# Hymba layer on eight cores: rounding last in each step, first units and x in pieces, token norms from rows of x

## The chip, the cores and the metric

The kernel runs on the 8 cores of one Trainium2 chip. Each core computes 64 tokens of the output and, for them, the keys and states of the tokens before. The time is that of the slowest core in microseconds of device time. Each core has TensorE (PE), VectorE (DVE), ScalarE (ACT), GpSimd (POOL) and SyncE (SP), which here only issues transfers.

## The reference, cut to what matters

One layer for 512 tokens of width 2048, in float32:

```python
h = _rms_norm(x, g_pre)
proj = einsum('bld,df->blf', h, w_in)
c_q, c_kv, k_rope, gate_mla, u_ssm, gate_ssm = split(proj)
mla_out = _mla(c_q, c_kv, k_rope, positions, ...)      # 8 heads, causal
ssm_out = _s5(u_ssm, ...)                              # 64 groups of 16 channels, 64 complex states
mixed = concatenate([mla_out * silu(gate_mla), ssm_out * silu(gate_ssm)])
return x + _rms_norm(einsum('blf,fd->bld', mixed, w_out), g_post)
```

`_rms_norm(x, g)` is `x * rsqrt(mean(x*x) + 1e-6) * g`. The factor of a token, `rsqrt(...)`, is the same for all channels, so the kernel multiplies it in after the products with `w_in`.

## The kernel before

**Data.** `x_cols` holds x transposed, 16 tiles (k) of 128 channels by 512 tokens. The weights are cut into units of 128 x 2048 float32 (1 MiB), fetched in their order of use, which PHASE1 and PHASE2 list by hand:

```python
PHASE1 = ("u0", "u1", "qa", "u2", "qb", "u3", "gm0a", "u4", "gm0b", "u5", "gm1a", "u6", "gm1b", "u7", "ckva", "ckvb",
          "ckvc")
```

u0 to u7 (one unit each) are the state space input, 128 channels by all 512 tokens, accumulated over 16 k. qa and qb, gm0a to gm1b (two units each) are halves of own blocks: 512 columns for the core's 64 tokens. ckva to ckvc are the latent keys and values. Unit numbers are u0 = 0, u1 = 1, qa = 2 and 3, u2 = 4, qb = 5 and 6, u3 = 7, gm0a = 8 and 9, u4 = 10, gm0b = 11 and 12, u5 = 13, gm1a = 14 and 15, u6 = 16, gm1b = 17 and 18, u7 = 19. There are six ring buffers in `w_raw` and one separate one, `past_raw`, for u2. SP asks for the units in order, and each waits for `w_used` of the unit whose buffer it takes: unit 7 waits for u0, 8 for u1, 10 for unit 3, 13 (u5) for u3, 16 (u6) for u4, 19 (u7) for u5, the two units of gm1b for those of gm0b.

**Two parts of float32.** For the u tiles and ckv a product is three matmuls of the rounded type fp32r: high by high, high by low, low by high (`three`, L472 to L474). ACT makes the high part of a unit (`round_unit`, L462), DVE the low part (`remainder`, L468), which it writes over the raw unit. Three buffers hold high parts. ACT makes the high part of x with the gain g_pre (L539), DVE the low part (L1012). The own blocks take the raw unit in plain float32 (`rows`, L1255).

**Start.** u0 and u1 are computed together, four k at a time, into banks 0 and 1. ACT squares each x tile (L544), DVE adds 11 of them (L1021) and POOL 5 (L839). Before the last four k TensorE sums over the channels with a matrix of ones (`token_norms`, L1244 to L1248); ACT takes roots (L559), DVE reciprocals (L1035); the results are `inv_row` (per token along the free axis) and `inv_col` (per token by partition). Only then may u0 and u1 be evacuated.

**Steps.** Behind each element of PHASE1 every engine does what tables name for it. TensorE: the element, then chunk_inputs(C_AFTER) (L1306), own_transpose (L1282), transpose_weights (T_AFTER, L1294). ACT: store_u (u tile to memory), rounding of the units in ROUND_AFTER, own_use, mats_evac, load_u2 (the tile back in another order, 8 transfers). DVE: u_evac (L1044), remainder of the units in ROUND_AFTER, chunk_weights_imag (W_AFTER, L735 to L738), chunks (C_AFTER, L1078 to L1087), own_evac (L1063). POOL makes the powers of the states and its half of the chunk weights. chunk_inputs(b) writes bank 7 and so waits for `hist_ready` of chunks(b - 1), for the evacuated transposes (`mats_ready`) and for `u2_in`. ROUND_AFTER puts u3's rounding behind u1, u4's behind qa, u5's behind u3, u6's behind u4, u7's behind u5, ckva's behind gm1a, ckvb's behind u6, ckvc's behind u7.

Of the kernel before, what the change touches and what calls it, by code (L numbers as in the profile page):

```python
# [13 lines left out]
P = 128  # L14
CORES = 8
SEQ = 512
D = 2048
# [75 lines left out]
APART = (1, 3, 5, 7, 9)  # L93
MAIN = tuple(k for k in range(KT) if k not in APART)


# [44 lines left out]
U2_AFTER = {"u1": (0, 1), "u4": (2,), "gm0b": (3,), "u5": (4,), "gm1a": (5,), "u6": (6,), "u7": (7,)}  # L141
# [3 lines left out]
for _w in SPLIT[HRING:]:  # L145
    ROUND_AFTER.setdefault(KIND[max(HI_BEFORE[_w], RAW_BEFORE[_w], last("u1"))], []).append(_w)
O_AFTER = {"u3": 0, "u5": 1, "ckva": 2}
OWN_BANK = (2, 3, 2, 3, 2)
# [5 lines left out]
def hybrid_layer(nc, a, out):  # L154
    ctx = ExitStack()
    with ctx:
# [82 lines left out]
        squares = sb("squares", [P, 2, SEQ], F32, early)  # L239
        sq_sum = sb("sq_sum", [P, SEQ], F32, early)  # L240

        sq_apart = u_own.rearrange("p b n -> p (b n)")
        sq_own = sb("sq_own", [P, 2 * OWN], F32, early)
# [61 lines left out]
        ctxt = probs[:, 0:2]  # L305
        glu_v = y_raw.rearrange("p b n -> p (b n)")
# [31 lines left out]
        S.x_sq = sem("x_sq")  # L338
        S.own_sq = sem("own_sq")
        S.sum_dve = sem("sum_dve")  # L340
        S.sum_pool = sem("sum_pool")
# [79 lines left out]
        S.c_ready = sem("c_ready")  # L421
        w_in = [sem(f"w_in{s}") for s in range(SLOTS)]
# [28 lines left out]
        def arrived(engine, w):  # L451
            engine.wait_ge(w_in[RAW_SLOT[w]], 16 * LOADS[w])

        def lo_ready(pe, w):
            pe.wait_ge(S.lo_dve, NTH[w] + 1)
# [8 lines left out]
        def remainder(v, w):  # L464

            v.wait_ge(S.hi_done, NTH[w] + 1)
            n = size(w)
            v.tensor_tensor(lo(w)[:, 0:n], raw(w)[:, 0:n], hi(w)[:, 0:n].bitcast(F32), ALU.subtract  # L468
                            ).then_inc(S.lo_dve, 1)
# [6 lines left out]
        def square(k):  # L476

            n = (APART if k in APART else MAIN).index(k)
            return (own_ev if k in APART else squares)[:, n % 2], n
# [12 lines left out]
        def _(sp):  # L492
# [20 lines left out]
            load_unit(0)  # L513
            sp.dma_start(consts[:, 0:C_MASK], a["consts"][:, 0:C_MASK]).then_inc(S.consts_in, 16)
            for k in range(8):
                sp.dma_start(x_cols[:, 2 * k:2 * k + 2], a["x_cols"][:, 2 * k:2 * k + 2]).then_inc(x_in[k], 16)
                if k == 0:
                    load_unit(1)
                if k == 3:
                    sp.dma_start(pos[:, :], a["positions"]).then_inc(S.pos_in, 16)  # L520
                    sp.dma_start(braw[:, :, :, :], a["ssm_b"]).then_inc(S.b_in, 16)
            sp.dma_start(consts[:, C_MASK:C_COLS], a["consts"][:, C_MASK:C_COLS]).then_inc(S.table_in, 16)
            for w in range(2, UNITS):
                load_unit(w)
# [7 lines left out]
        def _(act):  # L532
            round_unit(act, 0)
            act.wait_ge(S.consts_in, 16)
            act.activation(prm[:, R_STEP], consts[:, C_STEP:C_STEP + PAIRS], ACT.Exp).then_inc(S.step_done, 1)
            for k in range(KT):
                if k % 2 == 0:
                    act.wait_ge(x_in[k // 2], 16)
                act.activation(h_hi[:, k], x_cols[:, k], ACT.Copy, scale=g_pre[:, k:k + 1]).then_inc(S.xhi_done, 1)  # L539
                place_, n = square(k)  # L540
                if n >= 2:

                    act.wait_ge(S.sum_pool if k in APART else S.sum_dve, n - 1)
                act.activation(place_, x_cols[:, k], ACT.Square).then_inc(S.x_sq, 1)  # L544
                if k == 1:
                    round_unit(act, 1)
                if k == 4:
# [3 lines left out]
                if k == 10:  # L551
                    act.wait_ge(S.angle_ready, 1)
                    act.activation(prm[:, R_S], prm[:, R_R], ACT.Sin).then_inc(S.trig_done, 1)
                    act.activation(prm[:, R_C], prm[:, R_M], ACT.Sin).then_inc(S.trig_done, 1)
            round_unit(act, SPLIT[2])

            act.wait_ge(S.const_done, 2)
            act.wait_ge(S.stat_done, 2)
            act.activation(inv_row[:, :], ps[:, 6], ACT.Sqrt, bias=eps[:, :], scale=1.0 / D).then_inc(S.rms_done, 1)  # L559
            act.activation(inv_col[:, :], ps[:, 7, 0:TT + 1], ACT.Sqrt, bias=eps[:, :], scale=1.0 / D  # L560
                           ).then_inc(S.rms_done, 1)
# [19 lines left out]
            act.activation(cos.rearrange("p t f -> p (t f)"), ang[:, 3], ACT.Sin).then_inc(S.rope_trig, 1)  # L581
            def store_u(b):
# [21 lines left out]
            for e in PHASE1[1:]:  # L604
                if e[0] == "u":
                    store_u(int(e[1:]))
                for w in ROUND_AFTER.get(e, ()):
                    round_unit(act, w)
                if e in O_AFTER:
                    own_use(O_AFTER[e])  # L610
                if e in T_AFTER:
# [6 lines left out]
                if e == "u7":  # L618
                    act.wait_ge(S.qsum_done, 1)
                    act.activation(q_inv, ps[:, 4, 256:256 + OWN], ACT.Sqrt, bias=eps[:, :], scale=1.0 / QR  # L620
                                   ).then_inc(S.q_root, 1)

# [189 lines left out]
        def _(pool):  # L812
# [19 lines left out]
            def add_square(k):  # L832
                place_, n = square(k)
                pool.wait_ge(S.x_sq, k + 1)
                if n == 0:
                    pool.tensor_copy(sq_apart, place_).then_inc(S.sum_pool, 1)
                else:
# [782 lines left out]
```

## Time and profile before

| | us |
|---|---|
| median of 3 runs | 360.72 |
| lowest, highest | 360.39, 367.08 |
| the profiled execution | 362.41 |
| its span on the slowest core (7) | 360.9 |
| spans of the eight cores | 352.2 to 360.9 |
| TensorE busy on core 7 | 297.0 |
| DVE, ACT, POOL busy | 166.6, 94.8, 137.0 |
| moved by DMA | 75.09 MB |

All figures are of one execution on core 7 unless another is named. A time in a row is counted from the start of the span. PE is TensorE's matmuls, PEclk the granted clock of TensorE as a share of 2.4 GHz, so 0.5 is the lower level of 1.2 GHz. The chain of waits follows the last instruction back to what released it.

### The profile page before, as it was taken

To read this page: it belongs to the slowest core of one execution; us is meant where nothing else is said; L and a number is where in the kernel's file an instruction comes from. 1 tells how busy PE (TensorE), PEld (TensorE's weight loads), DVE (VectorE), ACT (ScalarE), POOL (GpSimd) and SP (SyncE) were. 2 spreads that over 40 slices of the span, in tenths; PEclk is the share of its full clock that TensorE was granted. 3 is DMA by queue.
4 is the path that set the end of the run, shared out by engine and by line. 5 is a ranking of instruction groups with operands and counts; after the bars stand their busy time and mean duration, and the time that the engine had idled before them with its cause. 6 is when DMAs were issued, how large, how long until landed. Compare 5 with 4: busy or idle time off the path is not lost.

```text
span 360.9 us, 5119 instructions; the slowest of 8 cores (352.2 to 360.9 us)
## 1 busy us (share of the span) xinstructions
PE 297.0 (82%) x1728; PEld 199.8 (55%) x1728; DVE 166.6 (46%) x278; ACT 94.8 (26%) x147; POOL 137.0 (38%) x186
## 2 busy tenths in 40 slices
PE   0268699999981992894999998799888999999980
PEld 0146486676841870771879998547385334383320
DVE  0579964332507714937504177148882341010033
ACT  0779623020303104203102311802021431320032
POOL 0588787997530674415004060078830000000011
PEclk9999969999997897699699999999978879998996
DMA  6999919694748129309404404999999999999402
GB/s 173 288 315 318 297 47 296 225 260 116 293 131 277 32 66 294 70 8 270 110 0 150 144 3 146 277 324 323 312 318 326 304 306 331 311 331 301 172 0 58
DMA packets 44297, 75.09 MB, mean 208 GB/s; under 512 B 10736, under 2 KB 10864, under 8 KB 44016
## 3 DMA queue, kind: packets, MB, share of 16 engines
q1 hardware_dynamic: 33600, 68.47, 60.2%
q10 hardware_dynamic: 10672, 6.30, 6.6%
q8 instruction: 14, 0.23, 0.3%
q14 instruction: 11, 0.09, 0.1%
HBM read 72.14 MB, written 2.62 MB: 207 GB/s over the span
## 4 chain that ended last, share of the span: by engine, by line
PE 67%; issue 8%; DMA 8%; ACT 7%; DVE 5%; POOL 2%; ACTq 1%; DVEq 0%; POOLq 0%; SPq 0%
PE ps L1255 19%; PE ps L472 7%; PE ps L473 7%; PE ps L474 7%; DMA w_raw<-in_units 6%; ACT w_hi L462 2%; PE ps L1490 2%; PE ps L1453 2%; PE ps L1362 2%; PE ps L1306 2%; DMA u_scratch<-ev 2%; PE ps L1294 2%; PE ps L1436 2%; PE ps L1324 2%; PE ps L1325 2%
## 5 line engine op out<-in xcount | busy, mean ns | idle before, releaser
L472 PE MATMUL ps<-h_hi,w_hi 128*128 128x512 f32 x128 | 54.4, 425 | 19.8 <-DVE x_lo L1012 19.1
L473 PE MATMUL ps<-x_lo,w_hi 128*128 128x512 f32 x128 | 52.8, 412 | 0.0
L468 DVE TENSOR_TENSOR w_lo<-w_raw,w_hi 128x2048 fp32r<-128x2048 f32 (+2 forms) x10 | 25.2, 2519 | 44.9 <-ACT w_hi L462 44.9
L474 PE MATMUL ps<-h_hi,w_lo 128*128 128x512 f32 x112 | 45.9, 410 | 0.0
L472 PEld LDWEIGHTS ps<-h_hi,w_hi 128*128 128x128 f32 x128 | 25.5, 199 | 30.3 <-issue 25.0
L462 ACT ACTIVATE w_hi<-w_raw 128x2048 fp32r<-128x2048 f32 (+2 forms) x10 | 18.3, 1827 | 86.9 <-DMA w_raw<-in_units 48.6
L803 POOL TENSOR_TENSOR sall<-sall,g_post 64x512 f32<-64x512 f32 x2 | 2.5, 1262 | 86.3 <-DVE sall L1202 86.3
L1306 PE MATMUL ps<-u,mats 128*64 128x64 f32 x256 | 11.7, 259 | 22.1 <-DVE own_st L1080 22.1
L1255 PE MATMUL ps<-w_raw,h_own 128*64 128x512 f32 x128 | 29.0, 598 | 0.0
L473 PEld LDWEIGHTS ps<-x_lo,w_hi 128*128 128x128 f32 x128 | 25.6, 200 | 5.4
L735 POOL TENSOR_TENSOR cw<-powers,bbar 128x512 f32<-128x512 f32 x10 | 12.1, 1212 | 40.4 <-PE ps L1294 40.2
L474 PEld LDWEIGHTS ps<-h_hi,w_lo 128*128 128x128 f32 x112 | 22.3, 199 | 5.6
L1306 PEld LDWEIGHTS ps<-u,mats 128*64 128x64 f32 x256 | 10.5, 170 | 26.4 <-issue 26.4
L1324 PE MATMUL ps<-w_hi,h_hi 128*128 128x320 f32 x64 | 20.1, 314 | 0.0
L1325 PE MATMUL ps<-w_lo,h_hi 128*128 128x320 f32 x64 | 19.8, 309 | 0.0
L1326 PE MATMUL ps<-w_hi,x_lo 128*128 128x320 f32 x64 | 19.8, 309 | 0.0
L1044 DVE TENSOR_TENSOR ev<-ps,inv_row 128x512 f32<-128x512 f32 x8 | 5.5, 690 | 27.3 <-PE ps L474 27.1
L738 POOL TENSOR_TENSOR cw<-cw,tmp 128x512 f32<-128x512 f32 x10 | 16.9, 1694 | 1.4
L1255 PEld LDWEIGHTS ps<-w_raw,h_own 128*64 128x64 f32 x128 | 8.6, 136 | 16.0 <-issue 16.0
L1012 DVE SCALAR_TENSOR_TENSOR x_lo<-x_raw,consts,h_hi 128x512 fp32r<-128x512 f32 x16 | 14.4, 913 | 3.6 <-ACT squares L544 3.1
L1255 PE MATMUL ps<-w_raw,y_t 128*64 128x512 f32 x48 | 13.7, 722 | 0.0
L1202 DVE TENSOR_TENSOR sall<-ps,sall 64x512 f32<-64x512 f32 x4 | 2.7, 683 | 22.6 <-ACT sall L706 22.6
(244 smaller groups left out, 564.8 us busy)
## 6 DMA issues: line engine op xcount, KB each, us to landing
w_raw<-in_units SPq DMA_DIRECT2D x39, 1024.0 KB, 9.0
w_whole<-in_units SPq DMA_DIRECT2D x9, 1024.0 KB, 18.4
more_raw<-in_units SPq DMA_DIRECT2D x5, 1024.0 KB, 21.3
x_raw<-in_x_cols SPq DMA_DIRECT2D x8, 512.0 KB, 15.8
past_raw<-in_units SPq DMA_DIRECT2D x3, 1024.0 KB, 20.2
u_scratch<-ev ACTq DMA_DIRECT2D x8, 256.0 KB, 6.3
u<-u_scratch ACTq DMA_DIRECT2D x64, 32.0 KB, 3.4
c_bd<-in_ssm_c ACTq DMA_DIRECT2D x1, 1024.0 KB, 10.2
```

What stands on the lines that cost most here:

```text
L462: act.activation(hi(w)[:, 0:n], raw(w)[:, 0:n], ACT.Copy).then_inc(S.hi_done, 1)
L468: v.tensor_tensor(lo(w)[:, 0:n], raw(w)[:, 0:n], hi(w)[:, 0:n].bitcast(F32), ALU.subtract).then_inc(S.lo_dve, 1)
L472: pe.matmul(o, s_hi, m_hi, start=start, stop=False)
L473: pe.matmul(o, s_hi, m_lo, start=False, stop=False)
L474: return pe.matmul(o, s_lo, m_hi, start=False, stop=stop)
L738: engine.tensor_tensor(c, c, t, ALU.add if ri else ALU.subtract).then_inc(step, 1)
L1012: v.scalar_tensor_tensor(h_lo[:, k], x_cols[:, k], g_pre[:, k:k + 1], h_hi[:, k].bitcast(F32), ALU.mult, ALU.subtract).then_inc(S.xlo_done, 1)
L1255: mm = pe.matmul(ps[half, bank], x[:, k0 + k], raw(w)[:, 512 * k:512 * k + 512], start=start and k < 2, stop=stop and k >= 2)
L1306: m = pe.matmul(ps[64 * h:64 * h + 64, 7, NQ * k:NQ * k + NQ], mats[:, k, 64 * h:64 * h + 64], u2[:, b % 2, 2 * (k // 2) + h], start=True, ...
L1324: pe.matmul(o, h_hi[:, k, tok], hi(w)[:, cols], start=k == 0, stop=False)
L1325: pe.matmul(o, h_hi[:, k, tok], lo(w)[:, cols], start=False, stop=False)
L1326: mm = pe.matmul(o, h_lo[:, k, tok], hi(w)[:, cols], start=False, stop=k == KT - 1)
```

## The change

1. **Rounding last.** In each step ACT rounds after own_use, mats_evac and load_u2 instead of before them, and DVE's remainder comes after chunks, own_evac and chunk_weights_imag, in that order. u4's rounding moves from behind qa to behind qb.
2. **Pieces.** Units 0 and 1 and x come in four groups: piece of unit 0 (256 KB), two k of x, piece of unit 1, two k of x. They are rounded by pieces. Ahead of them comes only an 80 KB part of the constants; the identity and the rest come before unit 4. `pos` and `braw` come behind x.
3. **Norms from rows.** The host adds `x_rows`, x by tokens, in 8 parts of 128 x 1024 (512 KB each, 4 MiB more to load). They are fetched after unit 7 and before unit 8, into five places that are free then; parts 5 to 7 wait for the squares of parts 0 to 2. ACT squares each with a running sum; DVE adds the two halves; the root and the reciprocal are taken on four columns. DVE puts the factors on the diagonal of a 128 x 512 matrix, and TensorE multiplies it by ones: that is `inv_row`. This happens ahead of k = 8 of u3. The squares on ACT and the sums on DVE and POOL go.
4. **Banks.** u2 and u3 accumulate in banks 3 and 4, so that u0 to u3 need no evacuation before the norms. The own blocks q and gm0 both use bank 2, so gm0a waits for own_evac(0); own_transpose(0) moves from behind u3 to behind u4. mats_evac(0) and the loads of u2 for tiles 0 and 1 move to the step of u3 on ACT.

```diff
-U2_AFTER = {"u1": (0, 1), "u4": (2,), "gm0b": (3,), "u5": (4,), "gm1a": (5,), "u6": (6,), "u7": (7,)}
+NORMS_AT = 8
+U2_AFTER = {"u4": (2,), "gm0b": (3,), "u5": (4,), "gm1a": (5,), "u6": (6,), "u7": (7,)}
...
-O_AFTER = {"u3": 0, "u5": 1, "ckva": 2}
-OWN_BANK = (2, 3, 2, 3, 2)
+O_AFTER = {"u4": 0, "u5": 1, "ckva": 2}
+OWN_BANK = (2, 2, 3, 3, 2)
+U_BANK = (0, 1, 3, 4, 0, 1, 0, 1)
+ROW_PARTS = 2 * TT
+ROW_BUFS = 5
...
+            def load_rows(i):
+                if i >= ROW_BUFS:
+                    sp.wait_ge(S.rows_sq, i - ROW_BUFS + 1)
+                sp.dma_start(x_rows[i % ROW_BUFS], a["x_rows"][i]).then_inc(rows_in[i % ROW_BUFS], 16)
+
+            sp.dma_start(consts[:, C_FREQ:C_MASK], a["consts"][:, C_FREQ:C_MASK]).then_inc(S.consts_in, 16)
+            for g in range(4):
+                load_piece(0, g)
+                load_x(2 * g)
+                load_piece(1, g)
+                load_x(2 * g + 1)
+            sp.dma_start(pos[:, :], a["positions"]).then_inc(S.pos_in, 16)
+            sp.dma_start(braw[:, :, :, :], a["ssm_b"]).then_inc(S.b_in, 16)
             for w in range(2, UNITS):
+                if w == FIRST["u2"]:
+                    sp.dma_start(consts[:, 0:C_FREQ], a["consts"][:, 0:C_FREQ]).then_inc(S.rest_in, 16)
+                if w == FIRST["gm0a"]:
+                    for i in range(ROW_PARTS):
+                        load_rows(i)
+                    sp.dma_start(consts[:, C_MASK:C_COLS], a["consts"][:, C_MASK:C_COLS]).then_inc(S.table_in, 16)
                 load_unit(w)
...
@@ ACT, behind the sines of the rotary angles
+            for w in ROUND_AFTER["u1"]:
+                round_unit(act, w)
+
+            for i in range(ROW_PARTS):
+                act.wait_ge(rows_in[i % ROW_BUFS], 16 * (i // ROW_BUFS + 1))
+                act.activation(x_rows[i % ROW_BUFS], x_rows[i % ROW_BUFS], ACT.Square, accum_out=row_sums[:, i:i + 1]
+                               ).then_inc(S.rows_sq, 1)
+            act.wait_ge(S.rows_sum, 1)
+            act.activation(inv_col[:, 0:TT], inv_col[:, 0:TT], ACT.Sqrt, bias=eps[:, :], scale=1.0 / D
+                           ).then_inc(S.rows_root, 1)
+            act.wait_ge(S.stat_done, 2)
+            act.activation(inv_row[:, :], ps[:, 6], ACT.Copy).then_inc(S.rms_done, 1)
...
@@ ACT, steps
-            for e in PHASE1[1:]:
-                if e[0] == "u":
+            for e in PHASE1[2:]:
+                if e == "u3":
+                    mats_evac(0)
+                    for b in range(2):
+                        load_u2(b)
+                        store_u(b + 2)
+                elif e[0] == "u" and e != "u2":
                     store_u(int(e[1:]))
-                for w in ROUND_AFTER.get(e, ()):
-                    round_unit(act, w)
...
+                for w in ROUND_AFTER.get(e, ()):
+                    round_unit(act, w)
@@ DVE, steps
-                for w in ROUND_AFTER.get(e, ()):
-                    remainder(v, w)
-                if e in W_AFTER:
-                    chunk_weights_imag(v, W_AFTER[e])
                 if e in C_AFTER:
                     chunks(C_AFTER[e])
                 if e[:-1] in OWN_BLOCKS and e[-1] == "b":
                     own_evac(OWN_BLOCKS.index(e[:-1]))
+                if e in W_AFTER:
+                    chunk_weights_imag(v, W_AFTER[e])
+                for w in ROUND_AFTER.get(e, ()):
+                    remainder(v, w)
@@ TensorE
+                    if b == 3 and k == NORMS_AT:
+                        token_norms()
...
             def token_norms():
 
                 pe.wait_ge(S.const_done, 2)
-                pe.wait_ge(S.sum_dve, len(MAIN) + 1)
-                pe.matmul(ps[:, 6], ones[:, :], sq_sum[:, :], start=True, stop=True).then_inc(S.stat_done, 1)
-                for t in range(TT):
-                    pe.matmul(ps[:, 7, t:t + 1], sq_sum[:, P * t:P * t + P], ones[:, 0:1], start=True, stop=True)
-                pe.wait_ge(S.own_sq, 2)
-                pe.matmul(ps[:, 7, TT:TT + 1], sq_own[:, :], ones[:, 0:1], start=True, stop=True).then_inc(S.stat_done, 1)
+                pe.wait_ge(S.diag_done, TT)
+                pe.matmul(ps[:, 6], ones[:, :], diag, start=True, stop=True).then_inc(S.stat_done, 1)
+                pe.wait_ge(S.diag_done, TT + 2)
+                pe.matmul(ps[:, 7, 0:1], diag_own, ones[:, 0:1], start=True, stop=True).then_inc(S.stat_done, 1)
```

## Rows read from the trace of the kernel before

**Rows 1.** Span and mean granted clock of a core, from the view of cores.
```profile
core 7: 360.9 us, clock 0.922
```

**Rows 2.** Windows of core 7, then core 0; columns in the first line.
```profile
core 7: us, PE busy (x) PEld busy (x) DVE busy (x) ACT busy (x) POOL busy (x), PEclk, DMA share, GB/s
84.00:101.30 17.30, 17.30 (x84) 12.18 (x82) 5.99 (x6) 3.16 (x4) 9.35 (x13) 1.00 0.61 198
101.30:133.00 31.70, 22.68 (x187) 17.00 (x186) 15.40 (x24) 4.00 (x5) 13.94 (x23) 0.89 0.44 128
193.00:223.00 30.00, 29.63 (x231) 29.12 (x230) 15.24 (x41) 4.36 (x6) 7.47 (x7) 1.00 0.29 96
...
84.00:101.30 17.30, 17.30 (x108) 11.88 (x106) 6.44 (x6) 3.16 (x4) 14.64 (x17) 1.00 0.68 217
```

**Rows 3.** Waits of TensorE from 0 to 230 us: total, times, longest.
```profile
PE ps L1306 <- DVE own_st L1080: 22.1, 3, 9.0
PE ps L472 <- DVE x_lo L1012: 19.1, 4, 15.6
PE ps L1244 <- DVE sq_sum L1024: 3.1, 1, 3.1
```

**Rows 4.** Timelines of DVE (first three) and ACT: start, length, instruction, idle before.
```profile
101.76 0.69 DVE L1044 TENSOR_TENSOR ev<-ps,inv_row 128x512 f32<-128x512 f32 x1 [2.49 <-PE ps L474]
...
110.66 2.29 DVE L468 TENSOR_TENSOR w_lo<-w_raw,w_hi 128x2048 fp32r<-128x2048 f32 x1 [8.08 <-ACT w_hi L462]
...
114.87 1.15 DVE L1078 TENSOR_TENSOR folded<-ps,fold 128x448 f32<-128x448 f32 x2
...
108.65 1.91 ACT L462 ACTIVATE w_hi<-w_raw 128x2048 fp32r<-128x2048 f32 x1 [13.50 <-DMA w_raw<-in_units]
```

**Rows 5.** Timeline of TensorE: chunk_inputs(1).
```profile
116.30 1.97 PE L1306 MATMUL ps<-u,mats 128*64 128x64 f32 x32 [9.02 <-DVE own_st L1080]
```

**Rows 6.** The chain that ended last: start, share of time, what.
```profile
48.86 0.43 PE ps L474
...
54.35 3.58 PE ps L1255 x16
...
73.49 0.44 PE ps L472
...
84.89 0.84 PE ps L1282 x8
85.72 0.88 PE ps L1294 x8
...
101.66 6.85 DMA w_raw<-in_units
...
188.43 0.24 PE ps L474
...
208.11 1.08 PE ps L1306 x32
```

**Rows 7.** Timeline of ACT: its waits for units, and a table load.
```profile
9.02 1.28 ACT L462 ACT_TABLE_LOAD   x1 [9.02 <-DMA w_raw<-in_units]
...
16.61 1.91 ACT L462 ACTIVATE w_hi<-w_raw 128x2048 fp32r<-128x2048 f32 x1 [0.83 <-DMA w_raw<-in_units]
...
41.47 1.91 ACT L462 ACTIVATE w_hi<-past_raw 128x2048 fp32r<-128x2048 f32 x1 [1.00 <-DMA past_raw<-in_units]
46.60 1.28 ACT L559 ACT_TABLE_LOAD   x1 [3.22 <-PE ps L1248]
```

**Rows 8.** Instructions on the tile of x: ns least, median, most; first and last start.
```profile
L539 ACT ACTIVATE h_hi<-x_raw,consts x16: 707/710/724, 13.4 to 39.0; 128x512 fp32r<-128x512 f32 x16
L1012 DVE SCALAR_TENSOR_TENSOR x_lo<-x_raw,consts,h_hi x16: 737/742/1772, 14.7 to 41.0; 128x512 fp32r<-128x512 f32 x16
L544 ACT ACTIVATE squares<-x_raw x11: 614/617/637, 14.0 to 39.8; 128x512 f32<-128x512 f32 x11
```

**Rows 9.** Timeline of POOL: the end of chunk_weights(0).
```profile
70.09 1.27 POOL L738 TENSOR_TENSOR cw<-cw,tmp 128x512 f32<-128x512 f32 x1
```

**Rows 10.** DMA issues: line, count, KB each, median us to landing.
```profile
x_raw<-in_x_cols SPq DMA_DIRECT2D x8, 512.0 KB, 15.8
```

## What the change will do to the time

> **What bounds the kernel now.** I read the spans of all cores first [rows 1]: the slowest is core 7 with 360.9 us. The profiled run took 362.41 us, so 1.5 us lie outside the span, and the median of the runs shown is 360.72, 1.7 below the profiled run. Sums below are made against the span of 360.9; the median is taken to move by the same amount.
>
> Next the engines' busy time by stages [rows 2]. From 84 to 101 us TensorE is busy without a gap at a granted clock of 1.00 (2.4 GHz) and the DMA share is 0.61. In the next stage TensorE has holes, the mean clock is 0.89, and the DMA share 0.44: neither is the limit. Two more stages to 193 us look the same. From 193 to 223 TensorE is full again. What follows is PHASE2 with its weights.
>
> TensorE's waits [rows 3] name the holes: 22.1 us in three waits at chunk_inputs for DVE's `own_st`, 19.1 us for `h_lo` at the start, 3.1 us for the sum of squares. The timelines of DVE and ACT around the first of the three [rows 4] show the mechanism. Unit 16 (u6) is requested when u4 has been used; it lands at 108.65. ACT's rounding waits for it, DVE's remainder waits for ACT (8.08 us idle), and behind that remainder stand chunk_weights_imag and chunks(0), whose `hist_ready` chunk_inputs(1) needs. Yet u6 itself is wanted only some 40 us later. TensorE sits idle 9.02 us [rows 5].
>
> **The three stalls in PHASE1.** The change puts the rounding last in each step, on ACT and DVE, and chunks ahead of chunk_weights_imag. In the first case DVE then does chunks(0) right after u_evac(4), from 102.7 on; its part up to `hist_ready` took 1.4 us (114.87 to 116.30), the folds behind it as much again, so it is done by 105.6, ahead of gm0b's end at 107.3 (116.30 less the wait of 9.02). A rounding still blocks what comes behind it, now the next step's work. I went through it: its price is a DVE held until about 11 us after the unit was requested (7 to land, 1.9 ACT, 2.3 DVE [rows 4]), then 2.9 us of chunks; the chunk_inputs that needs these comes after a whole u tile of 11.4 us, with 3 us or more to spare. The tightest is chunks(4), 1.7 us ahead of chunk_inputs(5). POOL's weights follow the transposes by 4 us and are early too. So all 22.1 us go. With them goes the low clock after each: the chunk_inputs after a stall takes 1.97 us [rows 5], against 1.08 for one without [rows 6], 0.9 us each or 2.7; the eight transposes behind it suffer like it, 2.7 for three, and the query sum and the head of a u tile 0.7: 6.1 us in all. At least the 2.7 is certain, so this term has bounds of 2.7 and 6.1.
>
> From the end of u3 (84.88) to the end of u7 (188.67) [rows 6] are 103.8 us, so after the change 103.8 - 22.1 - 6.1 = **75.6 us**. As a cross-check by elements [rows 6]: four own half blocks of 3.6, four u tiles of 11.4 (73.49 to 84.89), six chunk_inputs of 1.1, and seven sets of transposes, two own_transposes and a query sum of about 1.0 each are 76.6.
>
> **The start, by DMA.** The whole time to 43 us DMA is the clock, and the change adds bytes to it. I build a landing line: unit 0, small constants (174 KB), x0 and unit 1 had landed at 16.6, 2.67 MiB; with x1 to x7, `braw`, table, units 2, 3 and unit 4 it is 10.05 MiB at 41.47 (each landing is where ACT's wait for it ended [rows 7]). That is 3.37 us per MiB. After the change the order is 80 KB of constants, six MiB of pieces and x, then `braw`, units 2, 3, the rest of the constants, unit 4 (9.68 MiB: lands at 40.2), units 5, 6 (47), unit 7 (50.3), the eight row parts of 0.5 MiB (63.8), table, units 8, 9 (71.8), unit 10 = u4 (75.2), 11, 12 (82), 13 = u5 (85.4).
>
> TensorE starts when x0 has landed: 0.84 MiB, a little less than unit 0 at 9.02 [rows 7], say 8.5, plus 0.71 ACT and 0.74 DVE [rows 8] and hops, about 10.2 instead of 15.6 [rows 3]. x comes in groups 5.3 us apart and ACT (3.7 us a group) and DVE (3.9) keep up, now that the squares (0.62 each on ACT [rows 8], about as much on DVE and more on POOL) are gone. TensorE runs the first 24 matmuls at the low level of 1.2 GHz (0.43 each [rows 6]) to about 22, then 72 at 0.235 (a 48th of 11.4): u1 ends at about 39, against 54.36 (57.94 less 3.58). qa (3.6) ends at 42.5. **But u2 waits for its unit:** 40.2 + 1.91 + 2.35 and hops = 44.8. So of the 15 us won here only 57.9 - 44.8 = 13.1 come through. u2 to 56.3, qb to 59.9, u3's first half to 65.6.
>
> **The norms.** What is removed is 3.1 us of wait [rows 3] and about 3 us of matmuls between u0/u1 groups. What is added is a chain behind the last row part: 63.8, ACT square of 1024 columns (between 0.62 for 512 [rows 8] and 1.91 for 2048 columns [rows 7], taken 1.05, plus 0.2 for its sum), a reduce of 0.3, the square root with its table load of 1.28 [rows 7] and 0.3, a reciprocal of 0.3, and four DVE products of 128 columns (nearest row 0.74 for 512 [rows 8], so 0 to 3.0 for four; taken 0.9): 68.3. TensorE is at k = 8 of u3 at 65.6, so it **waits 2.7 us**, then 1.2 us for the wide matmul and 0.5 for the other, then 24 matmuls, 5.7: u3 ends at 75.7. I add 0.3 for a clock that may be low after these waits; a whole u tile at the low clock would be 9 us more, a bound. Below, if the row parts land 3 us sooner, the wait is gone. **u3 ends at 76.0, 8.9 us earlier.**
>
> The banks: with banks 3 and 4 for u2 and u3, `ps` 0 and 1 may stay unread until inv_row is there; nothing waits for u_evac(0) before u4. own_block(1) shares bank 2 and waits for own_evac(0), ready at about 73.6 against 76.7. u4 needs unit 10 rounded: 75.2 + 4.3 = 79.5, against TensorE's 80.3. POOL gets its sines about 2 us earlier and no longer adds squares or waits for `stat_done`, so its tables come some 2 us sooner. TensorE wants the first nine us sooner; they stood 14 us ahead of T(0) (71.4 [rows 9] against 85.7 [rows 6]), which leaves 6 to 7.
>
> A page bears on the landing line. On this trace a core gets 3.37 us per MiB, 311 GB/s, while all eight load. The Trainium skill ("HBM Reference", Specifications) gives about 358 GB/s per core with both cores of a pair streaming. By that the rows would land near 57.6, no wait for norms or for u2 would be left, and the end would be about 5 us earlier, 318.5, an estimate. The trace's rate decides here.
>
> **Sum.** 8.9 up to u3, and (22.1 + 6.1) up to u7: 37.1 us. After u7 nothing of the change lies on the path: the loads of PHASE2 wait for buffers that ckva to ckvc free, and shift with them. 360.9 - 37.1 = 323.8 for the span, 360.72 - 37.1 = **323.5** for the median.
>
> **Rivals.**
> - **A part of the stalls stays** (0.13). A rounding still stands ahead of the next step's chunks, and ACT issues 8 loads of u2 before it. For it: the margins of 1.7 to 3 us. Against: a u tile of 11.4 us in between. Half of 28.2 back: 337.5; the cases reach from 330 to 346.
> - **Faster than 318** (0.05): the landing line is pessimistic and TensorE alone bounds up to u7.
> - **The chip holds its clock down** (0.03). TensorE would be dense from 45 to 186 us where it now pauses. If the granted clock were 0.81 from 76 to 186, that is 110 x 3/13 = 25 us: 349. Against it: core 0 and core 7, of either die, at 1.00 in their dense stretches at the same time [rows 2]. The Trainium skill ("TensorE: Matmul & The Clock Gate", part 1) has a limiter that takes a die to 13/16 once three of its cores run dense matmuls. By that rule the time is this 349; the trace disagrees so far, with granted 1.00 on both dies.
> - **The row copy comes late; slower than before** (0.03). Parts 5 to 7 wait for buffers. If each were fetched alone, at the x transfers' median of 15.8 us from issue to landing [rows 10], or at 18, they would land 47 to 54 us after 54, norms at 105 to 112, and u3 ends 37 to 44 us later than I say: 361 to 368. From a delay of 44 us on, the kernel is slower by 2%. Against it: the three buffers they wait for are squared by 57, before the parts ahead have landed, so the requests overlap.
> - **It does not do what it says** (0.02): DVE's own_st chain late for another cause, 355 to 360.
>
> **How the numbers follow.** The likeliest case has 0.74 and reaches from 318 (all DMA waits hidden) to 330 (2 us more at each of three waits). To hold 8 in 10, the range takes in the near half of the first rival: 317 to 336. Two per cent, 7.2 us, is about what a measurement can tell. Faster by more: 0.74 + 0.13 + 0.05 + 0.03 = 0.95. Same: 0.03. Slower: 0.02.
>
> **What would show it.** In the profile after: TensorE's wait for `own_st` gone and chunk_inputs at 1.08 us; first matmul near 10; u2 waiting for `past_lo` near 44.8, a new wait of some 2 us; a wait in the middle of u3 for the diagonal, until about 68; u3 ending at 76, u7 at 151.6, the stretch from there to the end as long as before, 172.2 us (360.9 - 188.7). It would be wrong if DMA moved less than 300 GB/s before 70 us, if DVE showed waits for ACT's `w_hi` just ahead of chunks with TensorE idle beside them, or if the clock were below 0.95 between 76 and 150.

## The result, and the profile after

The changed kernel took 340.67 and 341.49 us in its two undisturbed executions, against 360.39 to 361.95 before: a ratio of 0.9448, 95% interval 0.939 to 0.9505, some 20 us. Its median of 349.34 us (340.67 to 372.02) holds two executions in which cores of a die ran at a lower clock; here and below the ratios and comparisons leave such executions and cores out. The forecast was 323.5 us, range 317 to 336: the sign was right, a little over half of the gain came.

The view of cores, after; the line answers to [rows 1]. The slowest is now core 0.

```profile
core 0: 340.0 us, clock 0.928
```

TensorE's waits on core 0, 0 to 230 us, after (total, times, longest); they answer to [rows 3]. The profile names a tile by its allocation, which later uses share: `u_own` is here the place of the diagonal, `pow_t` that of q_sq, ACT's square of q.

```profile
PE ps L480 <- DVE x_lo L1038: 10.8, 1, 10.8
PE ps L480 <- DVE past_lo L476: 6.1, 1, 6.1
PE ps L1337 <- DMA u<-u_scratch: 4.6, 1, 4.6
PE ps L1378 <- ACT pow_t L651: 4.5, 1, 4.5
PE ps L1276 <- DVE u_own L1111: 2.6, 1, 2.6
```

Three things are to be seen. The 22.1 us for `own_st` are gone. The start is as forecast in kind: one wait for x (10.8, forecast 10.2), one for u2's unit (6.1, forecast 2.3), one for the diagonal (2.6, forecast 2.7). And two waits stand there that the forecast did not have: chunk_inputs(0) for the load of u2 (L1337), and the query sum for ACT's q_sq (L1378).

TensorE's timeline on core 0 around them, after; the first and last chunk_inputs lines answer to [rows 5].

```profile
97.77 1.98 PE L1337 MATMUL ps<-u,mats 128*64 128x64 f32 x32 [4.59 <-DMA u<-u_scratch]
99.68 1.97 PE L1313 MATMUL ps<-consts,own_ev 128*128 128x64 f32 x8
101.44 1.92 PE L1325 MATMUL ps<-consts,cw 128*128 128x128 f32 x8
103.28 5.27 PE L1285 MATMUL ps<-w_raw,h_own 128*64 128x512 f32 x16
108.39 1.10 PE L1337 MATMUL ps<-u,mats 128*64 128x64 f32 x32
...
153.52 1.94 PE L1378 MATMUL ps<-pow_t,ones 128*128 128x64 f32 x8 [4.47 <-ACT pow_t L651]
```

On core 0 both waits cost more than their length. Behind the first, chunk_inputs take 1.98 us and not 1.10, and gm0b's 16 matmuls 5.27 where a half block took 3.58 [rows 6]. The windows of core 0, after, columns as in [rows 2]:

```profile
76.00:92.00 16.00, 16.00 (x74) 11.05 (x73) 7.73 (x8) 2.90 (x3) 10.94 (x11) 1.00 0.99 292
...
45.00:58.00 13.00, 12.93 (x50) 10.18 (x50) 7.20 (x11) 6.78 (x12) 10.86 (x17) 0.86 0.96 316
...
168.00:200.00 32.00, 31.49 (x269) 30.93 (x265) 15.91 (x36) 6.59 (x9) 9.32 (x8) 1.00 0.37 116
```

```profile
97.70:103.20 5.50, 5.43 (x48) 5.09 (x48) 4.41 (x7) 1.85 (x3) 0.00 (x0) 0.50 0.78 258
103.20:108.50 5.30, 5.30 (x21) 1.69 (x22) 5.09 (x6) 1.65 (x3) 3.81 (x3) 0.68 0.27 59
108.50:112.00 3.50, 3.50 (x50) 3.13 (x47) 2.85 (x3) 2.00 (x3) 1.28 (x1) 1.00 0.86 216
```

The first fence has the stretch ahead of the wait (clock full, DMA share 0.99), u2's tile and the dense stretch of PHASE2. The second has what follows the wait: granted 0.50 (1.2 GHz), then 0.68 in the mean of gm0b, and full again from 108.5. It is not so behind every wait. From the start of chunk_inputs(0) to that of chunk_inputs(1) it takes 6.5 us on core 7, which did not wait, and as much on cores 2, 3 and 6 after waits of 0.5 to 1.9 us; it takes 8.1 on cores 1 and 4 after 2.4 and 2.6, 9.7 on core 5 after 2.9, and 10.6 on core 0.

The account of the slowest core, before (core 7) and after (core 0), in the three stretches of the forecast:

| stretch | before | after | change | forecast |
|---|---|---|---|---|
| to the end of u3 | 84.9 | 77.3 | -7.6 | -8.9 |
| end of u3 to end of u7 | 103.8 | 90.5 | -13.3 | -28.2 |
| end of u7 to the end | 172.2 | 172.2 | 0 | 0 |

So 14.9 of the 16.2 us between 323.8 and 340.0 are missing in the middle. The rows give them: two waits, 4.6 + 4.5 = 9.1; and the low clock behind them, 0.9 for chunk_inputs, 1.7 for the transposes, 1.6 to 1.7 for gm0b, 0.9 for the query sum, and 1.1 for u7, whose tile took 12.5 us (155.22 to 167.75) instead of 11.4. That is 15.3. Where neither wait is left the stretch takes 75.1 (e3 below), 0.5 less than forecast, and 75.1 + 15.3 = 90.4.

**Where the first wait comes from.** ACT's timeline on core 0, after:

```profile
71.75 0.60 ACT L609 ACTIVATE inv_row<-ps 128x512 f32<-128x512 f32 x1 [5.45 <-PE ps L1278]
...
73.48 1.14 ACTq L614 DMA_DIRECT2D u_scratch<-ev  x2
76.07 1.92 ACT L470 ACTIVATE w_hi<-w_raw 128x2048 fp32r<-128x2048 f32 x1 [3.66 <-DMA w_raw<-in_units]
77.89 1.09 ACT L583 ACTIVATE mats<-ps 128x512 f32<-128x512 f32 x2
80.91 8.13 ACTq L623 DMA_DIRECT2D u<-u_scratch  x8
89.12 1.01 ACTq L614 DMA_DIRECT2D u_scratch<-ev  x1
90.22 4.95 ACTq L623 DMA_DIRECT2D u<-u_scratch  x8
```

and the same work in the kernel before, ACT of core 7:

```profile
60.07 0.97 ACTq L584 DMA_DIRECT2D u_scratch<-ev  x2
...
65.83 9.75 ACTq L593 DMA_DIRECT2D u<-u_scratch  x16
```

The evacuation of u needs `inv_row`. In the kernel before it was ready at 52.2 us, when DVE's reciprocal ended (core 7):

```profile
48.84 3.35 DVE L1035 RECIPROCAL inv_row<-inv_row 128x512 f32<-128x512 f32 x1 [1.75 <-ACT inv_col L560]
```

With norms from the row copy it is there at 72.3, some 20 us later. So u0 and u1 are stored at 73.5 instead of 60.1, and load_u2(0) starts at 80.9 instead of 65.8. There it meets the weight units requested behind u4's: the DMA share is 0.99. The eight issues take 1.0 us each, where all 16 took 0.6 each before, and the last part lands at 97.8, when TensorE has been waiting since 93.2.

The norms are not the only thing that holds this load. The change also put it behind mats_evac(0) on ACT, which waits for the transposes behind u3. On core 0 mats_evac(0) had ended at 79.0 and the load, held by its store, came 1.9 us later. On core 7 it follows mats_evac(0) at once, and there it is early enough:

```profile
78.06 1.08 ACT L583 ACTIVATE mats<-ps 128x512 f32<-128x512 f32 x2 [2.31 <-PE ps L1325]
78.86 4.25 ACTq L623 DMA_DIRECT2D u<-u_scratch  x8
```

Core 7 has a DMA share of 1.03 from 76 to 92 us, its issues take 0.5 us each, and it does not wait. So a full queue alone does not make the wait; what else differs between the two cores was not found. No run moved the load ahead of mats_evac(0).

**Where the second comes from.** ACT around the query sum, first after (core 0), then before (core 7):

```profile
149.02 3.73 ACTq L623 DMA_DIRECT2D u<-u_scratch  x8
152.86 0.42 ACT L651 ACTIVATE pow_t<-q_lat 128x256 f32<-128x256 f32 x1 [8.49 <-issue]
```

```profile
167.93 4.13 ACTq L593 DMA_DIRECT2D u<-u_scratch  x8
172.16 0.42 ACT L617 ACTIVATE pow_t<-q_lat 128x256 f32<-128x256 f32 x1 [6.86 <-issue]
```

q_sq stands behind load_u2(6), which waits for u_store(6) to land. It was as late before. But there TensorE was in the third stall until 171.8 and then had chunk_inputs(5) and its transposes to do, so nobody saw it. Take the stall away, and every core waits 4.0 to 4.7 us for q_sq, most of the 5.2 that this stall had.

### The profile page after: what moved, and what is told of

Same layout as the page of the kernel before. It is cut to its first block, busy times and chain, and to the rows that moved or that the text cites. A ratio compares the mean times of both kernels' runs of the same rounds, so it can differ in the third digit from the quotient of the medians.

```text
span 340.0 us, 5094 instructions; the slowest of 8 cores (325.0 to 340.0 us)
## 1 busy us (share of the span) xinstructions
PE 293.5 (86%) x1720; PEld 197.3 (58%) x1720; DVE 158.1 (47%) x276; ACT 96.2 (28%) x155; POOL 123.6 (36%) x181
## 4 chain that ended last, share of the span: by engine, by line
PE 57%; DMA 14%; ACT 7%; SPq 6%; DVE 6%; issue 5%; ACTq 4%; DVEq 1%
PE ps L1285 19%; DMA past_raw<-in_units 5%; DMA u_scratch<-ev 4%; ACTq L623 4%; DMA u<-u_scratch 3%; PE ps L1355 3%; PE ps L1357 3%; PE ps L1356 3%; PE ps L480 2%; PE ps L481 2%; PE ps L482 2%; PE ps L1482 2%; PE ps L1393 2%; PE ps L1519 2%; DMA ev<-in_x_rows 2%
## 5 line engine op out<-in xcount | busy, mean ns | idle before, releaser
L480 PE MATMUL ps<-h_hi,w_hi 128*128 128x512 f32 x128 | 53.4, 417 | 16.9 <-DVE x_lo L1038 10.8
L481 PE MATMUL ps<-x_lo,w_hi 128*128 128x512 f32 x128 | 52.2, 408 | 0.0
L476 DVE TENSOR_TENSOR w_lo<-w_raw,w_hi 128x2048 fp32r<-128x2048 f32 (+2 forms) x8 | 17.6, 2195 | 38.4 <-ACT w_hi L470 38.4
L839 POOL TENSOR_TENSOR sall<-sall,g_post 64x512 f32<-64x512 f32 x2 | 2.5, 1258 | 84.9 <-DVE sall L1229 84.9
L1285 PE MATMUL ps<-w_raw,h_own 128*64 128x512 f32 x128 | 31.4, 634 | 0.0
L470 ACT ACTIVATE w_hi<-w_raw 128x2048 fp32r<-128x2048 f32 (+2 forms) x8 | 14.4, 1802 | 31.2 <-issue 24.1
L771 POOL TENSOR_TENSOR cw<-powers,bbar 128x512 f32<-128x512 f32 x10 | 13.9, 1392 | 25.1 <-PE ps L1325 24.6
L1355 PE MATMUL ps<-w_hi,h_hi 128*128 128x320 f32 x64 | 20.1, 315 | 0.0
L583 ACT ACTIVATE mats<-ps 128x512 f32<-128x512 f32 x16 | 8.7, 592 | 20.5 <-PE ps L1325 20.5
L774 POOL TENSOR_TENSOR cw<-cw,tmp 128x512 f32<-128x512 f32 x10 | 14.0, 1396 | 1.4
L1038 DVE SCALAR_TENSOR_TENSOR x_lo<-x_raw,consts,h_hi 128x512 fp32r<-128x512 f32 x16 | 11.3, 749 | 6.2 <-ACT h_hi L568 6.2
L1337 PE MATMUL ps<-u,mats 128*64 128x64 f32 x256 | 9.9, 235 | 4.6 <-DMA u<-u_scratch 4.6
L1337 PEld LDWEIGHTS ps<-u,mats 128*64 128x64 f32 x256 | 9.2, 149 | 8.0 <-issue 8.0
```

Of the source, the lines that this page charges most:

```text
L470: act.activation(hi(w)[:, 0:n], raw(w)[:, 0:n], ACT.Copy).then_inc(S.hi_done, 1)
L480: pe.matmul(o, s_hi, m_hi, start=start, stop=False)
L481: pe.matmul(o, s_hi, m_lo, start=False, stop=False)
L771: engine.tensor_tensor(c, powers_view(b, 0), inputs_view(b, ri), ALU.mult).then_inc(step, 1)
L774: engine.tensor_tensor(c, c, t, ALU.add if ri else ALU.subtract).then_inc(step, 1)
L1285: mm = pe.matmul(ps[half, bank], x[:, k0 + k], raw(w)[:, 512 * k:512 * k + 512], start=start and k < 2, stop=stop and k >= 2)
```

## The experiments

My theory after the result (A): the rounding alone brings the gain; the two new waits, with the clock behind them, are what is missing. Rival (B): the new start is what gained. Rival (C): the middle stretch can't be 75.6 us whatever the waits, since units or DVE hold it. (In the expectation of e1 the letter C stands for another: that the order of the steps brings little.) e1 to e4 ran on one chip, each with one or two undisturbed executions, so their ratios are rough.

**e1, the rounding alone.** The kernel before, with the rounding last in each step (u3's kept in its place, since the old start needs it there) and chunks ahead of the weights. ACT's loop is changed likewise; DVE's part:

```diff
@@ DVE
-                for w in ROUND_AFTER.get(e, ()):
-                    remainder(v, w)
-                if e in W_AFTER:
-                    chunk_weights_imag(v, W_AFTER[e])
...
+                if e in W_AFTER:
+                    chunk_weights_imag(v, W_AFTER[e])
+                for w in ROUND_AFTER.get(e, ()):
+                    remainder(v, w)
```

> The kernel before with the first part of the change alone: rounding last in each step (but for u3's, which stays where it was), chunks ahead of chunk_weights_imag. Theory A (the stalls of chunk_inputs go, and what they hid comes up: the query sum then waits for ACT's squares of q, which stand behind eight loads of u2): the three waits for own_st, 22.1 us, and 6.1 us of low clock go, a wait of 4 to 4.5 us at the query sum with some 1.5 us of low clock comes, no wait at chunk_inputs(0); ratio 0.93 to 0.94, about 338 us. Rival B (the missing 15.8 us are all due to the new start and its DMA): no wait at the query sum, ratio 0.92. Rival C (the order of the steps brings little by itself): above 0.97.

Measured: 0.9327 (0.9247 to 0.9407), lowest 338.2 us. TensorE's waits on core 4, its slowest, 0 to 230 us (three of the rows):

```profile
PE ps L472 <- DVE x_lo L1014: 17.7, 4, 14.4
PE ps L1349 <- ACT pow_t L617: 4.1, 1, 4.1
PE ps L1246 <- DVE sq_sum L1026: 3.1, 1, 3.1
```

The old start is there, `own_st` is gone from the list, and the query sum waits 3.4 to 5.6 us on all cores; chunk_inputs(0) waits on no core; a later one, chunk_inputs(2), waits 0.9 on core 3. One part of the change gives all of what the change gives (0.9448, and 0.9337 in e5).

**e2, the new start alone.** The changed kernel with the old order in the steps (the edit of e1 the other way round, on ACT and DVE).

> The changed kernel with the order of before in the steps: rounding ahead, chunks behind chunk_weights_imag. Pieces, norms from rows, banks stay. Theory A: u3 ends 8 us earlier than before, as in the changed kernel; the three waits for own_st are back; the wait of chunk_inputs(0) for its load of u2, 0.5 to 4.6 us, is absorbed by the stall behind it or adds a few us; no wait at the query sum; ratio 0.975 to 0.99. If the start's bytes cost the later steps more than the start wins: ratio 1.0 or above.

Measured: 358.12 us in its one undisturbed execution, against 361.88 to 365.09 for the kernel before on the same chip. That is a ratio of 0.986, about 5 us, as theory A expected (0.975 to 0.99), but a single execution gives no interval. u3 ends at 74.9 to 76.8 us, against 79.0 to 84.9 before, 5.0 us earlier in the mean over the cores; u7 ends 3.6 us earlier. The waits of core 0, 0 to 230 us (two of the rows):

```profile
PE ps L1337 <- DVE own_st L1084: 18.6, 3, 6.9
...
PE ps L1285 <- DVE own_ev L1067: 1.2, 1, 1.2
```

The stalls are back with 18.6 to 20.1 us, and all cores wait 1.2 to 3.4 us at gm0a's rows. The stretch from the first transposes to the end of u7 is 102 to 107 us. chunk_inputs(0) waits for the load of u2 on one core alone, 1.0 us, since TensorE comes later to it. The start alone gains 1.4% where the rounding alone gains 6.7%: B falls.

**e3, q_sq ahead of load_u2(6).** The changed kernel with two statements of ACT exchanged:

```diff
-                for b in U2_AFTER.get(e, ()):
-                    load_u2(b)
                 if e == "u6":
                     act.wait_ge(S.fold_ready, 3)
                     act.activation(q_sq, q_lat[:, :, :], ACT.Square).then_inc(S.q_squared, 1)
+                for b in U2_AFTER.get(e, ()):
+                    load_u2(b)
```

> The changed kernel with ACT's square of q ahead of the loads of u2 for tile 6, nothing else. Theory A: the wait of 4.0 to 4.7 us at the query sum goes on all eight cores, with about 1.3 us of low clock behind it: 5 to 6 us less than the changed kernel, ratio to before about 0.93. If instead chunk_inputs(6) or POOL's tables are next by as much: no gain, the wait only moves.

Measured: 0.908 (0.8952 to 0.9209), lowest 327.59 us, against 0.9337 to 0.9448 for the change on two other chips. The wait is gone on every core, and more is won than the 5 to 6 us expected: from the query sum to the end of u7 it takes 12.2 us on all cores, against 13.8 to 15.3 in the changed kernel, so the low clock behind the wait had cost 2.5 us in the mean and not 1.3. TensorE and ACT of core 0:

```profile
136.16 1.09 PE L1325 MATMUL ps<-consts,cw 128*128 128x128 f32 x8
137.09 1.00 PE L1378 MATMUL ps<-pow_t,ones 128*128 128x64 f32 x8
```

```profile
133.48 0.42 ACT L649 ACTIVATE pow_t<-q_lat 128x256 f32<-128x256 f32 x1
135.34 5.08 ACTq L623 DMA_DIRECT2D u<-u_scratch  x8
```

From the end of u3 to the end of u7 it now takes 75.1 us on core 0, which has neither wait, and 81.9 on core 7, where chunk_inputs(0) waits 3.8. The forecast's 75.6 was the right length for a stretch without waits: C falls.

**e4, the load of u2 ahead of u5's unit.** The changed kernel, with SP holding the request of u5's first unit until tile 0 of u2 has landed:

```diff
+                if w == FIRST["u5"]:
+                    sp.wait_ge(u2_in[0], 16 * L)
                 load_unit(w)
```

> The changed kernel; SP waits for the load of u2 for tile 0 before it asks for unit 13 (u5) and those behind it. Theory A (the eight small loads of u2 for tile 0 are late because they share saturated DMA with units 13 to 15, which are not wanted yet): the issues on ACT take 4 us instead of 8, they land before u4 ends, and the wait of 0.5 to 4.6 us at chunk_inputs(0) is gone on every core with the low clock behind it; the time falls by up to 7 us where that core was the slowest, at least 2. Rival D (they are late because the request itself comes late, after the tile has been stored): the wait stays, and u5 may wait for its unit: no gain or slower.

Measured: 0.9327 (0.9247 to 0.9407), no better than the change. ACT of core 0:

```profile
78.60 3.71 ACTq L625 DMA_DIRECT2D u<-u_scratch  x8
...
91.96 1.91 ACT L470 ACTIVATE w_hi<-w_raw 128x2048 fp32r<-128x2048 f32 x1 [15.08 <-DMA w_raw<-in_units]
```

The issues take 0.46 us each instead of 1.0, and chunk_inputs(0) waits on no core. Nor does it in e6, e8 and e9, which hold another unit, while it waits on 27 of 32 cores in the four traces of kernels with the new start, the rounding last and no hold (the change, e3, e5, e10). So the units requested beside the load make it late enough to be waited for; that its own request comes late (rival D) is not enough by itself. But u5's unit is late now. ACT's rounding waits for it, the evacuations behind it wait, and the later chunk_inputs wait in place of the first, on core 5 for example (waits from 60 to 180 us):

```profile
PE ps L1339 <- ACT mats L585: 2.9, 1, 2.9
```

**e5, the changed kernel once more**, beside e6 to e8 on one chip.

> The changed kernel once more, on the chip and beside the runs of the next three, so that differences of 2 to 3% can be read within one set. Every theory: ratio 0.93 to 0.95; waits of 4 to 4.7 us at the query sum on all cores, of 0 to 4.6 us at chunk_inputs(0).

Measured: 0.9337 (0.9203 to 0.9471), with waits of 0.3 to 3.6 us at chunk_inputs(0) and of 3.6 to 4.9 at the query sum. Both repeat.

**e6, e3 with a later hold.** e3, with gm1a's unit and not u5's held on SP, until both first tiles of u2 have landed.

> The square of q ahead of the loads of u2 for tile 6, and SP waits for the loads of u2 for tiles 0 and 1 before it asks for units 14 and 15 (gm1a), which are used some 30 us later; unit 13 (u5) is no longer held. Theory A: unit 13 is rounded in time, the small loads share DMA with less, the wait at chunk_inputs(0) shrinks to under 1 us on all cores and no new one comes at chunk_inputs(1): ratio 0.895 to 0.905, the span of the slowest core near the forecast 324 to 327. Rival (units 11 to 13 alone already saturate DMA for that long): as the kernel with the query square alone, 0.91.

Measured: 326.86 us at the lowest, but 333.48 and 334.40 in the next two, so no ratio is given, and theory and rival stay open in the time. chunk_inputs(0) waits on no core, but two later ones wait 0.3 to 1.8 (for u2) and 0.8 to 1.0 us (for `mats`) on six cores. The hold was longer than it had to be, which led to e9.

**e7, e1 with q_sq ahead of load_u2(6).** Both halves of the cure on the old start.

> The kernel before with rounding last and with the square of q ahead of the loads of u2 for tile 6; start, norms and banks as before. Theory A (waits behind a stall, not the start, held back the gain): no wait at the query sum, 75 to 77 us from the first transposes to the end of u7; about 331 us, ratio 0.91 to 0.92. What the new start then adds can be read against the next kernels: 6 to 8 us by its own account (first transposes at 77 to 79 instead of 83 to 86). If the new start is worth nothing even so, this kernel is as fast as those with it.

Measured: 0.919 (0.9092 to 0.9287), lowest 332.25 us; no wait at the query sum.

**e8, two of the diagonal's four products on ACT.** e6 with

```diff
+            act.wait_ge(S.inv_done, 1)
+            act.wait_ge(S.rest_in, 16)
+            for t in range(2, TT):
+                act.activation(diag[:, P * t:P * t + P], ident, ACT.Copy, scale=inv_col[:, t:t + 1]
+                               ).then_inc(S.diag_done, 1)
@@ DVE
-            for t in range(TT):
+            for t in range(2):
```

> As the kernel that holds gm1a, with two of the four products for the diagonal on ACT instead of DVE, where they took 0.3 to 1.3 us each beside POOL's work. Theory A: the chain of the norms is last in the middle of u3, so its wait of 1.8 to 4.0 us shrinks by 1 to 2 us and the end by as much, ratio 0.89 to 0.90. Rival (the rows' landing or the low clock is what counts): no change against the kernel that holds gm1a.

It asks why the products took more than the forecast gave them. DVE of core 0, the changed kernel:

```profile
66.39 0.18 DVE L1107 RECIPROCAL inv_col<-inv_col 128x4 f32<-128x4 f32 x1 [1.77 <-ACT inv_col L606]
66.75 3.12 DVE L1111 TENSOR_SCALAR u_own<-consts,inv_col 128x128 f32<-128x128 f32 x4 [0.18 <-DVE inv_col L1107]
```

In e8, core 0, DVE and ACT:

```profile
66.36 1.85 DVE L1119 TENSOR_SCALAR u_own<-consts,inv_col 128x128 f32<-128x128 f32 x2 [0.18 <-DVE inv_col L1115]
```

```profile
66.33 0.69 ACT L614 ACTIVATE u_own<-consts,inv_col 128x128 f32<-128x128 f32 x2 [0.43 <-DVE inv_col L1115]
```

The chain is 1.3 us shorter, and u3's transposes begin at 73.5 to 76.9 us instead of 76.5 to 80.2 in e6. The time does not follow as far as these few executions tell: 327.28 us at the lowest and then 332.20, against 326.86 and 333.48 in e6. On four cores a wait of 2.7 to 3.5 us for `own_st` has come at chunk_inputs(2): on core 0 ACT's rounding of the held unit starts only at 110.05, and DVE's remainder and chunks stand behind it.

**e9 to e11, what the new start is worth.** All on one chip, with more executions each. e10 is e3 again, e11 is e7 again: they differ by the new start alone. e9 is e3 with the request of gm1a's unit held until the first tile of u2 has landed, and no longer:

```diff
+                if w == FIRST["gm1a"]:
+                    sp.wait_ge(u2_in[0], 16 * L)
                 load_unit(w)
```

> The changed kernel with q_sq ahead of load_u2(6), and the request of the unit of gm1a held back on SP until the first tile of u2 has landed (in the run before it waited for the second too). Theory (the wait at chunk_inputs(0) is the load of u2 behind a full queue of weight units): chunk_inputs(0) waits under 1 us on all cores, against 0 to 4 in the version without the hold; the waits of 1.0 to 1.5 us at the later chunk_inputs, which the hold on both tiles brought, shrink to under 0.7; end of u3 to end of u7 75 to 77 us; undisturbed time 324 to 329. Rival (the hold only moves the wait): the sum of the waits at all chunk_inputs stays 2 to 4 us and the time is that of the version without a hold, 328 to 332.

> The changed kernel with q_sq ahead of load_u2(6), and nothing else, beside the next run on one chip. Together they price the new start alone, with the rounding last and the query wait gone in both. Theory (what u3's end gains goes through to the end): u3 ends at 76 to 78 us, 5 to 8 before the next run, and the undisturbed times differ by as much: 327 to 331. Rival (the gain of the start is lost later, in waits for the load of u2 or in the stretch after u7): end of u3 as early, but the times within 2 us of each other.

> The kernel before with the rounding last in each step (u3's kept in its old place) and q_sq ahead of load_u2(6), with the old start. Theory: u3 ends at 82 to 86 us, middle stretch 74 to 78, undisturbed time 332 to 337, 5 to 8 above the run with the new start. Rival: within 2 us of it.

| | ratio | end of u3, mean | chunk_inputs(0) waits | end of u7, mean |
|---|---|---|---|---|
| e11, old start | 0.9128 (0.9094 to 0.9162) | 82.1 | 0 | 157.3 |
| e10, new start | 0.9102 (0.9071 to 0.9133) | 77.5 | 0 to 4.2 | 155.6 |
| e9, new start, hold | 0.9028 (0.8993 to 0.9064) | 77.9 | 0 | 153.3 |

(Means over the cores, in e9 over six.) The new start brings u3's end 4.6 us forward, and the end of u7 only 1.7. In time it brings 1 us or none (331.07 to 333.37 us in e10, 331.81 to 333.58 in e11, intervals that overlap): for e10 and e11 the rival on record was right. The waits at chunk_inputs(0), 2.0 us in the mean over e10's cores, and the clock behind them, 1.0 in the mean, are the 2.9 us lost between. Core 0 of e10 and core 0 of e9, waits of TensorE from 0 to 230 us:

```profile
PE ps L1337 <- DMA u<-u_scratch: 4.2, 1, 4.2
```

```profile
PE ps L1339 <- DMA u<-u_scratch: 1.6, 1, 1.6
```

(the 1.6 stands at a later chunk_inputs, at 116 us). And the load of u2's tile 0 in e11 and in e9, ACT of core 0, then the windows from 76 to 92 us of e10 and of e9:

```profile
65.63 9.45 ACTq L593 DMA_DIRECT2D u<-u_scratch  x16
```

```profile
80.13 4.07 ACTq L625 DMA_DIRECT2D u<-u_scratch  x8
```

```profile
76.00:92.00 16.00, 16.00 (x74) 11.05 (x73) 7.47 (x8) 2.19 (x3) 10.78 (x10) 1.00 0.98 323
```

```profile
76.00:92.00 16.00, 16.00 (x75) 11.03 (x74) 8.07 (x9) 3.50 (x4) 10.46 (x10) 1.00 0.71 206
```

With the old start the load is through before TensorE wants it. With the new one it is late, behind a full queue; the hold takes the DMA share from 0.98 to 0.71 and the wait away. With the rounding last, only then does the start pay: e9 lies 0.0100 x 365 = 3.7 us under e11, with intervals apart. The hold on the old start was not run; there the load makes no core wait. Both theories on record for e9 were partly right: one core waits 1.6 and one 0.9 us later on, six wait nowhere in the stretch. e9 is the fastest measured here by ratio, 9.7% under the kernel before; its undisturbed executions took 326.83 to 330.32 us.

## Why the prediction was right or wrong

**The three stalls: right.** All 22.1 us went, and e1 shows that the order in the steps did it. ACT and DVE do round late as forecast, and where nothing else waits the stretch takes 74.9 to 75.2 us (seven of e11's eight cores), against 75.6 forecast. There the clock's term was sized well too: 103.8 - 22.1 - 75.1 = 6.6, against 6.1.

**The start: right in its sum for the slowest core, partly by luck, with two sizes off.** First matmul 10.8 (10.2), u2 at 45.1 (44.8), norms' matmul at 70.0 (68.3), end of u3 77.3 (76.0). The diagonal products were sized at 0.9 and took 3.12, which is just past my upper bound of 3.0; u1 ended at 35.2 and not 39, since only the first six matmuls came 0.43 us apart and not 24 of them. That one won nothing, as u2's unit had to land anyway: it did at 39.9, against 40.2 by the landing line, and the wait for it was 6.1 us. The window from 45 to 58 us shows 316 GB/s at a DMA share of 0.96. The Trainium skill ("HBM Reference", Specifications) has about 358 GB/s per core; the trace shows less. By the page's figure u2's unit would have landed some 3 us sooner, an estimate (7 MiB at 2.93 us each instead of 3.37), so about half of this wait would be left, and none for the norms.

The luck is in the cores. I read the start off core 7, whose u3 had ended last of all eight, and the 7.6 us compare it with core 0, whose own u3 moved from 79.6 to 77.3. The mean over the cores went from 81.1 to 78.8 only, 2.3 and not 8.9. On seven cores the second half of u3 took 6.4 to 7.4 us behind the norm wait, against 5.7 on core 0 and in my sum; I had set 0.3 for it.

**The step that failed first: "nothing waits for u_evac(0) before u4".** True to the word, and I stopped there. What stands behind u4 is chunk_inputs(0), and it needs u_evac(0), its store, and the eight loads of load_u2(0). The later norms, and the load's new place behind mats_evac(0), move it 15 us (65.8 to 80.9), into a stretch of full queues. I costed the banks of the moved evacuation, not the DMAs that it feeds. 4.6 us on core 0, 0 on core 7.

**The step that failed second: from "So all 22.1 us go" to 22.1 in the sum.** The waits for `own_st` went, but not all of their time came back. I asked of each wait whether DVE would be in time for it, never which other producer had been late in its shadow. q_sq at 172.2 and the stall's end at 171.8 could be read side by side in the trace of before. 4.5 us on core 0.

**And the term of the clock.** I gave back 6.1 us, as if no wait were left between u3 and u7. With two waits left, core 0 paid about 6.3 us for a low clock instead.

**The signs of being wrong.** Two of the three that I had named appeared. Core 0, after:

```profile
0.00:70.00 70.00, 50.48 (x200) 35.65 (x201) 32.34 (x50) 33.38 (x54) 40.13 (x71) 0.95 0.94 282
76.00:150.00 74.00, 68.47 (x478) 48.61 (x476) 48.74 (x64) 17.75 (x20) 42.18 (x49) 0.93 0.75 214
```

The clock of 0.93 from 76 to 150 us (I had set 0.95) told of the first wait. The 282 GB/s up to 70 us (I had set 300) told nothing: my own landing line, 3.37 us per MiB from 7.6 us on, gives 277 there, and the units landed on it.

**The rest: right.** 172.2 us after u7, as before, on the slowest core. Over cores and kernels it runs from 165 to 177 us, without an order in it that I could find; that stays open.

**The rivals.** "A part of the stalls stays" held the time (330 to 346) by another mechanism than the one that came. "The chip holds its clock down" fell: the dense window of 168 to 200 us was granted 1.00, and so were all eight cores of e11 from 92 to 110, busy without a gap. Core 0 of e11:

```profile
92.00:110.00 18.00, 18.00 (x142) 13.13 (x141) 9.38 (x12) 3.32 (x4) 11.06 (x9) 1.00 0.63 203
```

By the limiter of the Trainium skill ("TensorE: Matmul & The Clock Gate", part 1) this would be 13/16; these rows disagree. The row copy was not late (the squares were summed by 64.4 us on core 0), and the kernel does what it says.

## What to carry to other kernels

When a stall is taken away, list every other producer that its consumer meets in the stretch behind it, with the time at which each was ready in the old trace: what was ready inside the stall is the next wait. When a value comes later (here the norms), follow it through stores and loads to the last consumer, and read at the new place, not at the old, what is requested beside its transfers and what its issues stand behind on their engine. An earlier start is worth only what the queues behind it can follow; e10 against e11 shows 4.6 us that became 1.7. Read a gain in an early stretch off every core: the one that ends last may be an exception.

## What had not been expected of the hardware

- Small DVE operations beside POOL. Four products of 128 columns on core 0 took 274 ns at the least and 972 in the median, 2.8 to 3.5 us for the four on the cores looked at, while POOL ran tensor operations of 1.1 to 1.3 us one behind another. Two such products on ACT at the same moment took 0.69 us together (e8). That POOL is the cause fits both, but was not isolated.
- The issue of a small DMA on ACT can double in time, with the same instruction and size: 1.0 us at a DMA share of 0.99 (core 0 of the changed kernel), 0.5 at 0.71 (core 0 of e9). The share does not set it alone: core 7 of the changed kernel took 0.5 at 1.03.
- What a wait can cost behind it: after 4.6 us of idle time at chunk_inputs(0), core 0 ran 5.5 us at a granted clock of 0.50 and gm0b at 0.68, though TensorE was busy without a gap. That is 4.2 us on top of a wait of 4.6 (0.9, 1.7 and 1.6 above). The same chunk_inputs without a wait ran at full clock on core 0 of e9, 1.15 us. After waits of up to 1.9 us the other cores of that execution lost nothing, after 2.4 to 2.9 us they lost 1.6 to 3.2.
